# Row transposes by DMA from ScalarE's queue in place of TensorE transposes, in a two-layer streaming encoder on eight cores

## The diff under test

Normalised chunks are no longer transposed by TensorE, but by a DMA transpose from their `xbf` slot into `xT`, issued from ScalarE's queue right behind the cast (only the first four chunks of the first block keep the TensorE transposes). The chunks loaded for the next block go the same way. In the gate stage, groups 0 and 1 of a half run one after the other before the next half; groups 2 to 5 keep their order. The weight slots of groups 0 and 1 are given back together.

```diff
+    def transpose_dma(cc, s_):
+        S.add("act", lambda e: e.dma_start_transpose(out=xT[:, :, cc * 128:(cc + 1) * 128], in_=xbf[:, s_, :]),
+              reads=[("xbf", s_)], writes=[("xT", cc)], dma_chan=("xt", cc))
...
     def fetch_pend(cc, s_, us):
         def run():
-            transpose_chunk(cc, s_)
+            transpose_dma(cc, s_)
...
     def cast_chunk(cc, lag):
...
-        after(lag, lambda: transpose_chunk(cc, s_), ("xT", cc))
+        if cc < 4:
+            after(lag, lambda: transpose_chunk(cc, s_), ("xT", cc))
+        else:
+            transpose_dma(cc, s_)
...
             if make_bf:
                 s_ = xslot(cc)
                 S.add("act", lambda e: e.copy(out=xbf[:, s_, :], in_=xres[:, cc, :]), reads=[XK], writes=[("xbf", s_)])
-                after(lag, lambda: transpose_chunk(cc, s_), ("xT", cc))
+                transpose_dma(cc, s_)
...
-        for g in range(6):
-            nf, nu = (4, 4) if g < 5 else (2, 2)
+        for gs in ((0, 1), (2,), (3,), (4,), (5,)):
             for sub in subs:
                 need_xT([sub["c0"] + c for c in range(sub["nch"])])
-                for fi in range(nf):
-                    gu_block(sub, g, fi, nf)
-            for j in range(nu):
-                done(base + U_GU0 + 4 * g + j)
+                for g in gs:
+                    nf = 4 if g < 5 else 2
+                    for fi in range(nf):
+                        gu_block(sub, g, fi, nf)
+            for g in gs:
+                for j in range(4 if g < 5 else 2):
+                    done(base + U_GU0 + 4 * g + j)
```

More of the change, by code:

```diff
@@ L838, in stage_a, with stage_b @@
                   reads=[("lrs", cc), "mhalf"], writes=[("lrs", cc)])
-        def stage_b(sub, c, cc, make_bf, store, lag):
+        def stage_b(sub, c, cc, make_bf, store):
             XK = ("xres", cc)
@@ L885, in out_chunk @@
             pay()
-            owed.append((sub, c, cc, True, False, {0: 11.0, 1: 9.0, 2: 7.0}.get(left, 5.5)))
+            owed.append((sub, c, cc, True, False))
             if left == 0:
@@ L892, in down_chunk @@
             stage_a(cc, pb)
-            stage_b(sub, c, cc, l == 0, l == 1, 9.0)
+            stage_b(sub, c, cc, l == 0, l == 1)
         def gu_block(sub, g, fi, nf):
@@ L930, in block_layer @@
         after(6.0, lambda: load_ln(ln_ffn_g, ln_ffn_b, l))
-        for g in range(6):
-            nf, nu = (4, 4) if g < 5 else (2, 2)
+        for gs in ((0, 1), (2,), (3,), (4,), (5,)):
             for sub in subs:
                 need_xT([sub["c0"] + c for c in range(sub["nch"])])
-                for fi in range(nf):
-                    gu_block(sub, g, fi, nf)
-            for j in range(nu):
-                done(base + U_GU0 + 4 * g + j)
-            if g == 3 and l == 1 and bi + 1 < len(blocks):
+                for g in gs:
[5 more added lines that the diff above has]
+                    done(base + U_GU0 + 4 * g + j)
+            if gs == (3,) and l == 1 and bi + 1 < len(blocks):
                 fetch["list"], fetch["i"] = chunks_of(bi + 1), 0
```

## What the kernel has to compute

```python
def trunk_layer(x, ...):
    proj = jnp.einsum('bsd,de->bse', x, w_in)              # 1024 -> 2048
    u, v, xb, gb, gc, h = jnp.split(proj, cuts, axis=-1)
    v = layer_norm(v, v_norm_g, v_norm_b)
    out_a = chunk_mlp(u, v, w_spatial, b_spatial)
    out_b, pool_state = pool_mixer(xb, pool_prefix, pos0, w_pool, pool_scale)
    out_c, conv_state = short_conv(gb, gc, h, conv_prefix, conv_w)
    mix = jnp.einsum('bse,ed->bsd', jnp.concatenate([out_a, out_b, out_c], axis=-1), w_out)
    x = layer_norm(ALPHA * x + mix, ln_mix_g, ln_mix_b)
    hid = jax.nn.silu(jnp.einsum('bsd,df->bsf', x, w_gate)) * jnp.einsum('bsd,df->bsf', x, w_up)   # 1024 -> 2816
    ffn = jnp.einsum('bsf,fd->bsd', hid, w_down)
    x = layer_norm(ALPHA * x + ffn, ln_ffn_g, ln_ffn_b)
```

## Baseline

| | before |
|---|---|
| time, median | 5416.15 us |
| the profiled execution: its time / its span | 5417.79 us / 5416.3 us |
| TensorE (PE) busy | 5344.7 us, 99% |
| VectorE (DVE) busy | 2203.9 us, 41% |
| ScalarE (ACT) busy | 1503.0 us, 28% |
| GpSimd (POOL) busy | 682.2 us, 13% |
| DMA queues of hardware / software, share of 16 engines | 24.0% / 11.2% |
| granted TensorE clock, mean of a core | 0.996 to 0.997 |

### Profiler output for the unedited kernel

The page is one execution under the profiler, slowest core; times in us unless marked ns, Lnnn a source line. Parts: engine busy times, 40 slices in busy tenths (PEclk is TensorE's granted clock), DMA queues, the critical chain, the costliest instruction groups (busy, mean ns, idle before and its releaser), DMA issues.

```text
span 5416.3 us, 65218 instructions; the slowest of 8 cores (5413.6 to 5416.3 us)
## 1 busy us (share of the span) xinstructions
PE 5344.7 (99%) x27508; PEld 2524.9 (47%) x27508; DVE 2203.9 (41%) x3248; ACT 1503.0 (28%) x2321; POOL 682.2 (13%) x938
## 2 busy tenths in 40 slices
PE   6999999999999999999999999999999999999999
PEld 3554554444444444444444444444444444444444
DVE  3425425335262442625335261442626244261533
ACT  3313312323132231313223141232313223131331
POOL 1101212111020111101021020210102011120111
PEclk8999999999999999999999999999999999999999
DMA  6753755222242232422343132521324223242221
GB/s 155 179 119 75 175 131 150 70 85 84 86 150 72 81 96 90 145 70 82 94 137 93 55 110 81 151 79 61 107 80 142 86 74 94 90 140 86 80 73 59
DMA packets 157878, 550.84 MB, mean 102 GB/s; under 512 B 19038, under 2 KB 20496, under 8 KB 157456
## 3 DMA queue, kind: packets, MB, share of 16 engines
q1 hardware_dynamic: 118128, 417.67, 24.0%
q0 software_dynamic: 39456, 128.99, 11.2%
HBM read 525.44 MB, written 83.01 MB: 112 GB/s over the span
## 4 chain that ended last, share of the span: by engine, by line
PE 92%; DVE 5%; issue 1%; another core or an unknown queue 1%; ACT 1%; DMA 0%; SPq 0%; POOL 0%; DVEq 0%; POOLq 0%; ACTq 0%
PE ps L911 46%; PE ps L866 26%; PE ps L650 12%; PE ps L593 4%; DVE xres L824 2%; DVE xres L842 2%; PE ps L417 2%; DVE xres L845 1%; PE ps L772 1%; ACT sscr L831 0%; DMA bmat<-b_spatial 0%; PE ps L801 0%; ACT xT L420 0%; DVE smalls L828 0%
## 5 line engine op out<-in xcount | busy, mean ns | idle before, releaser
L911 PE MATMUL ps<-xT,ring 128*128 128x512 bf16 (+1 forms) x11968 | 2518.4, 373 | 7.1 <-ACT xT L420 7.1
L911 PEld LDWEIGHTS ps<-xT,ring 128*128 128x128 bf16 x11968 | 1167.9, 98 | 1331.5 <-issue 9.1
L866 PE MATMUL ps<-ring,hid 128*128 128x512 bf16 x7920 | 1739.6, 379 | 0.0
L916 DVE TENSOR_TENSOR hid<-sscr,ps 128x512 bf16<-128x512 f32 x748 | 502.4, 672 | 1927.1 <-PE ps L911 1877.4
L866 PEld LDWEIGHTS ps<-ring,hid 128*128 128x128 bf16 x7920 | 768.2, 98 | 897.9 <-issue 0.9
L914 ACT ACTIVATE sscr<-ps 128x512 f32<-128x512 f32 x748 | 438.1, 586 | 1901.2 <-PE ps L911 1901.2
L834 POOL TENSOR_SCALAR smalls<-smalls 128x1 f32<-128x1 f32 x264 | 283.8, 1075 | 3633.3 <-ACT sscr L831 3633.2
L650 PE MATMUL ps<-xT,ring 128*128 128x512 bf16 (+1 forms) x3264 | 721.1, 376 | 1.7 <-DVE sscr L573 1.7
L824 DVE SCALAR_TENSOR_TENSOR xres<-xres,ps 128x1024 f32<-128x1024 f32 x264 | 321.6, 1218 | 675.7 <-PE ps L866 675.7
L831 ACT ACTIVATE sscr<-xres,smalls 128x1024 bf16<-128x1024 f32 x264 | 303.5, 1150 | 1020.3 <-DVE smalls L828 1020.3
L650 PEld LDWEIGHTS ps<-xT,ring 128*128 128x128 bf16 x3264 | 309.9, 98 | 350.1 <-issue 3.3
(11 more groups left out here) (69 smaller groups left out, 1233.8 us busy)
## 6 DMA issues: line engine op xcount, KB each, us to landing
ring<-wbf SPq DMA_DIRECT2D x630, 512.0 KB, 6.2
ring<-wun POOLq DMA_DIRECT2D x90, 512.0 KB, 14.5
wbf<-ring SPq DMA_DIRECT2D x90, 512.0 KB, 13.5
yp<-xres POOLq DMA_DIRECT2D x64, 512.0 KB, 3.3
xres<-xp POOLq DMA_DIRECT2D x60, 512.0 KB, 9.9
xbf<-xp POOLq DMA_DIRECT2D x56, 256.0 KB, 7.2
lng<-ln_mix_g SPq DMA_DIRECT2D x16, 512.0 KB, 14.9
lnbt<-ln_mix_b SPq DMA_DIRECT2D x16, 512.0 KB, 16.2
```

The source lines that it names most:

```text
L866: S.add("pe", lambda e, k=k, hf=hf, w=w: e.matmul(ps[:, pb + hf, :], lhsT=src(k, cc * 128, (cc + 1) * 128), rhs=w[:, hf * 512:(hf + 1) * 5 ...
L911: S.add("pe", lambda e, kc=kc, b=b, w=w: e.matmul(ps[:, b, 0:T], lhsT=w, rhs=xT[:, kc, t0:t1], start=(kc == 0), stop=(kc == 7)), reads=xk ...
L916: S.add("dve", lambda e: e.tensor_tensor(out=hidv(f, t0, t1), in0=sscr[:, f % 2, 0:T], in1=ps[:, banks[1], 0:T], op=ALU.mult), reads=[PS(b ...
```

## Measured

The edit hardly moved the run time (-0.2%).

The change made the kernel faster by a fifth of a per cent: ratio to the kernel before 0.998, 95% interval 0.9971 to 0.999, over 19 executions of each. Many of them ran at a lower clock on some cores, so the plain medians (5455.45 and 5763.11 us) mislead and the ratio compares only the undisturbed ones, 5402 to 5408 us against 5415 to 5418 us. The profiled execution took 5406.86 us, its span is 5405.3 us.

The account below looks back on a forecast made before the run. It took TensorE, busy 99% of the span, to bound the kernel: 5416 us, less 120 for removed transposes, plus 38 for waits on DMA latency, gives 5334 us, range 5275 to 5640.

Parts of the forecast that it names:

- the likeliest class, within 2%: Whole kernel: time within 2% of before, chance 0.42, against 0.25 for faster and 0.33 for slower by over 2%.
- rows that land late: Before the gate stage, each of 16 layer passes: transfer latency beyond 3.6 us makes TensorE wait, 38 us in all.
- loses its copies out of PSUM and issues the DMAs instead: ScalarE's stream: PSUM copies go, DMA issues come; no time was put on this in the sum.
- The gain: TensorE's stream: 260 chunks move to DMA at 0.44 us each, 114 us, with idle before transposes about 120 us.
- The latency: Before each pass's gate stage: transpose lands in 6 us, 3.6 us hidden, wait 2.4 us per pass, 38 us in all.
- The second half: Gate stage's second half: its transposes have two groups, 27 us, to hide in.
- The way to slower: DMA queue serialises transposes at 10 us each: chunk 3 lands 25 us late per pass, about 5900 us in all.

## Afterwards

### Why the prediction was wrong

It forecast 5334 us, a gain of 82 us; the kernel gained about 11. The range held the time, and the likeliest class, within 2%, came true, but by luck: the one cost that the prediction set against the gain was rows that land late, and what took the gain away was another.

- **The main cause, which the prediction lacked: in the first block ScalarE was held while issuing DMA transposes.** Single issues took up to 29.2 us instead of 1.23, and the Silu and the normalisation of v stood behind them in ScalarE's stream, so that TensorE stopped three times, 80.5 us in all on the slowest core. With the transposes issued from SyncE's queue instead, and nothing else changed, these waits were gone and the kernel took 5290.71 us, against about 5405 with ScalarE's queue. What holds an issue is shown in part: with half the bytes in most of the first block's weight loads the three waits shrank to 49.2 us and the kernel took 5371.71 us. What holds it for the rest stays open.
- **The step that failed** is the sentence that ScalarE "loses its copies out of PSUM and issues the DMAs instead". The sum puts these issues at nothing: it took the issue as free for whatever follows it on ScalarE, and it took one later pass as the picture of all 16. The first two passes carry the cast loads and the stores of all weights; they grew from 445.9 and 409.0 to 475.3 and 460.9 us, while a later pass shrank from about 323 to about 315.5.
- **Where the lost time went.** On core 3, passes 1 and 2 took 936.2 us with ScalarE's queue and 831.2 us with SyncE's. Of these 105 us, 80.5 are the three waits. About 13 are longer matmuls: TensorE was busy 819.3 us against 806.1 for the same work. The granted clock of the two passes was 0.93 and 0.94, where it was 0.97 and 1.00 with SyncE's queue; while TensorE stood still in a wait it fell to 0.50, the lower of its two levels, and the 54 matmuls behind the first wait took 14.58 us, 0.27 us each instead of 0.22. The other 11 us are mostly shorter waits. The largest difference, 5.6 us, lies near the start, where an issue held for 12.87 us delays a cast on ScalarE that VectorE, and then TensorE, waits for.
- **The gain: right.** The prediction put the removed transposes at 0.44 us of TensorE's stream per chunk, about 120 us in all. With the transposes issued from SyncE, where nothing stood in the way, the kernel was about 126 us below the kernel before.
- **The latency: too long, and misplaced.** It estimated 6 us per transpose from plain transfers, a wait of 2.4 us in each pass, 38 us in all. The median landing in the later passes was 3.4 us, inside the 3.6 us that it had worked out as hidden, and on the slowest core only one later pass waited for rows, 7.5 us.
- **The second half: right.** It counted on two gate groups, 27 us, to hide the second half's transposes. With one group, as in the order of before, and the transposes still on ScalarE's queue, TensorE waited 76.9 us for transposed rows in the later passes, and the kernel took 5490.53 us, 1.4% more than before.
- **The way to slower did not come.** It was transposes that pass one at a time at 10 us each. The Trainium skill has 1309 ns for a 128x128 bf16 DMA transpose ("VectorE: DVE Perf Modes", section "The three transpose paths"); eight of those in a row would be 10.5 us, an estimate from that figure. Here a chunk of eight landed in a median of 3.4 us in the later passes.

### What to carry to other kernels

A DMA that is issued by a compute engine stands in that engine's stream: before moving one there, ask not only when its data lands but what stands behind its issue if the queue does not take it at once, and look at the stretch where the DMA engines are fullest, not at the steady state. The same transfers issued from SyncE made TensorE wait nowhere here, though SyncE also issues the weight loads that TensorE needs: these came early enough. Work that needs no new data (here a second gate group of the same half) can hide a longer path for the next rows.

### What the runs showed of the hardware that was not expected

- The issue of a DMA transpose occupied ScalarE for 1.23 us in the median of the later passes and for up to 29.18 us in a stretch in which the DMA engines were full; while it was held, ScalarE ran nothing else. Issued from SyncE it took the same 1.23 us, and up to 16.23 us.
- A DMA transpose of a 128x1024 bf16 chunk was 1056 packets (274,560 over 260 transposes) and landed in a median of 3.4 us in the later passes, beside 6.0 us for the 256 KB cast loads of the rows.
- Beside other transfers the same transpose took up to 43.0 us to land in the first block and 16.8 us in the later passes.
